# Layer 2's query, key and two gate projections as six seven-product pairs

**Profile.** How to read it: one execution, slowest core, us unless ns; L and a number is a source line. 1 busy time by engine, 2 the same in 40 slices (tenths; PEclk the granted TensorE clock), 3 DMA queues, 4 the chain that set the end, 5 groups by cost and what they waited for, 6 DMA issues and landing times.

```text
span 1567.5 us, 28363 instructions
## 1 busy us (share of the span) xinstructions
PE 1537.4 (98%) x10796; PEld 1443.8 (92%) x10796; DVE 889.9 (57%) x1718; ACT 617.5 (39%) x1350; POOL 600.1 (38%) x679
## 2 busy tenths in 40 slices
PE   8999999999999999999999999999999999999998
PEld 7999999899999999999998668999999999977897
DVE  7966557676676767675766554004574421189414
ACT  7533223444444444444444443012231221289421
POOL 2644324233433433334332524540222323189622
PEclk9999999999999999999999999999999999999999
DMA  4233322111111121111125977669844223444233
GB/s 177 95 108 108 115 76 73 31 51 45 55 45 45 45 59 47 42 48 45 46 94 179 340 249 253 217 220 321 295 171 160 98 72 121 169 138 137 87 136 122
DMA packets 107978, 193.31 MB, mean 123 GB/s; under 512 B 10450, under 2 KB 70499, under 8 KB 107555
## 3 DMA queue, kind: packets, MB, share of 16 engines
q1 hardware_dynamic: 96260, 153.98, 29.8%
q10 hardware_dynamic: 6208, 21.26, 3.5%
q0 software_dynamic: 5376, 16.26, 2.8%
HBM read 137.36 MB, written 56.18 MB: 123 GB/s over the span
## 4 chain that ended last, share of the span: by engine, by line
PE 87%; DVE 3%; SPq 2%; DMA 1%; issue 1%; ACT 1%; POOL 1%; DVEq 0%
PE ps L129 11%; PE ps L2738 11%; PE ps L1375 9%; PE ps L892 7%; PE ps L1443 7%; PE ps L809 6%; PE ps L2978 4%; PE ps L1427 4%; PE ps L1381 3%; PE ps L1388 3%; PE ps L1410 2%; PE ps L1411 2%; PE ps L1412 2%; PE ps L1414 2%; PE ps L1413 2%; PE ps L3415 2%
## 5 line engine op out<-in xcount | busy, mean ns | idle before, releaser
L1070 POOL TENSOR_SCALAR b_prob<-b_prob,b_share 128x896 f32<-128x896 f32 (+7 forms) x128 | 96.9, 759 | 301.4 <-DVE b_share L1290 300.2
L2406 POOL CAST w_hi_d<-w_raw_d 128x1024 fp32r<-128x1024 f32 x32 | 35.6, 1112 | 271.2 <-PE ps L129 107.2
L1166 ACT ACTIVATE b_pth<-ps 128x512 fp32r<-128x512 f32 (+1 forms) x160 | 86.2, 555 | 90.7 <-PE ps L1427 82.2
L1158 ACT ACTIVATE b_prob<-ps,b_least 128x896 f32<-128x896 f32 (+7 forms) x128 | 94.9, 744 | 57.7 <-DVE b_least L1282 57.3
L1282 DVE CUSTOM_DVE_ANT_0 ps<-ps,b_mask 128x896 f32<-128x896 f32 (+7 forms) x128 | 97.4, 761 | 29.5 <-PE ps L1414 27.9
L1295 DVE TENSOR_TENSOR b_ptl<-ps,b_pth 128x512 fp32r<-128x512 f32 (+1 forms) x160 | 99.2, 633 | 22.2 <-ACT b_pth L1166 21.3
L1375 PE MATMUL ps<-cqh,b_w_hi 128*128 128x344 f32 x300 | 97.2, 324 | 0.3 <-DVE b_ql L1220 0.3
L1375 PE MATMUL ps<-cql,b_w_hi 128*128 128x344 f32 x300 | 96.2, 321 | 0.0
L1375 PE MATMUL ps<-cqh,b_w_lo 128*128 128x344 f32 x300 | 95.9, 320 | 0.0
L1443 PE MATMUL ps<-b_pth,b_vh 128*128 128x256 f32 x320 | 91.4, 286 | 2.0 <-DVE b_ov L1306 1.8
L1443 PE MATMUL ps<-b_pth,b_vl 128*128 128x256 f32 x320 | 89.7, 280 | 0.0
(11 more groups left out here) (433 smaller groups left out, 4720.6 us busy)
## 6 DMA issues: line engine op xcount, KB each, us to landing
w_raw_d<-in_w_tiles SPq DMA_DIRECT2D x38, 512.0 KB, 4.2
c_pages<-in_cache_pages SPq DMA_DIRECT2D x80, 160.0 KB, 4.0
gate_scratch<-a_stage ACTq DMA_DIRECT2D x16, 512.0 KB, 2.6
o_scratch<-b_ov POOLq DMA_DIRECT2D x64, 128.0 KB, 2.6
q_scratch<-f_qst ACTq DMA_DIRECT2D x16, 512.0 KB, 3.6
s_q<-q_scratch SPq DMA_DIRECT2D x32, 256.0 KB, 3.9
b_gate<-gate_scratch SPq DMA_DIRECT2D x60, 128.0 KB, 2.7
c_pages<-in_cache_pages POOLq DMA_DIRECT2D x48, 160.0 KB, 4.5
```

Of the source, the lines that this page charges most:

```text
L1070: nc.gpsimd.tensor_scalar(prob[:, n % 4, 0:keys], prob[:, n % 4, 0:keys], share[:, n % 4:n % 4 + 1], 1.0, ALU.mult, ALU.mult).then_inc(nor ...
```

**Timings so far.**

| | before |
|---|---|
| median of three runs | 1569.19 us |
| profiled execution: time / span | 1569.18 / 1567.5 us |
| granted TensorE clock | 0.999 |
| TensorE (PE) busy | 1537.4 us, 98% |
| VectorE (DVE) busy | 889.9 us, 57% |
| ScalarE (ACT) busy | 617.5 us, 39% |
| GpSimd (POOL) busy | 600.1 us, 38% |
| chain that ended last: share on PE | 87% |
| rate of all DMA over the span | 123 GB/s |

**Computes.**

```python
D_MODEL = 1024; SWA_Q = 1024; SWA_KV = 256; SWA_IN = 2 * SWA_Q + 2 * SWA_KV
def swa_project(h, w_in):
    b, s = h.shape[:2]
    z = h @ w_in
    q = z[..., :SWA_Q].reshape(b, s, SWA_KV_HEADS, SWA_GROUP, SWA_HEAD_DIM)
    k = z[..., SWA_Q:SWA_Q + SWA_KV].reshape(b, s, SWA_KV_HEADS, SWA_HEAD_DIM)
    v = z[..., SWA_Q + SWA_KV:SWA_Q + 2 * SWA_KV].reshape(b, s, SWA_KV_HEADS, SWA_HEAD_DIM)
    gate = z[..., SWA_Q + 2 * SWA_KV:]
    return q, k, v, gate

def reference(...):
    ...
        ap = rmsnorm(hp, pre_norm[i])
        a_s = rmsnorm(hs, pre_norm[i])
        ...
            q, k, v, gate = swa_project(ap, swa_w_in[l])
            o = swa_prompt_attention(q, k, v, swa_sinks[l])
            mp = gated_out(o, gate, swa_w_o[l])
```

**Modification.** Eight query tiles, two key tiles and gate tiles 3 and 4 are computed in six pairs. A pair splits the contraction and the columns into halves, and takes seven products (4 contraction steps, 3 part products, 2 chunks of 258 columns) in place of eight. Sums of the inputs (`t_sum`) are made once, sums of the weights (`s_buf`) once a pair, and `join` adds the products into the pair's two result rows. Gates 0, 1 and 2 run as plain tiles ahead of the pairs, gates 5, 6 and 7 behind them, the last with the samples' scores. The queries' parts have one staging buffer (`qst`) in place of two; the split weights go through five places. Functions that layer 1 has in the same form (`in_two`, `source`, `moving`) are left out of the diff below, as are the numbers of the semaphores.

```diff
-    qst = at("f_qst", [P, 2, 2, TOK], 167040, R32)
-    qtmp = at("f_qtmp", [P, 2, TOK], 183552)
+    stage = at("f_stage", [P, 2, TOK], 131904)
+    qst = at("f_qst", [P, 2, TOK], 191808, R32)
     gate = at("f_gate", [P, 2, TOK], 191808)
+    quarter = KH * HALF * 4
+    t_hi_at, t_lo_at = {1: 90624, 2: 115392, 3: 167040 + quarter, 4: 149952}, {1: 90624 + quarter, 2: 115392 + quarter,
+                                                                               3: 167040, 4: 149952 + quarter}
+    t_hi = {n: at(f"f_t{n}_hi", [P, KH, HALF], o, R32) for n, o in t_hi_at.items()}
+    t_lo = {n: at(f"f_t{n}_lo", [P, KH, HALF], o, R32) for n, o in t_lo_at.items()}
+    t_sum = {n: at(f"f_t{n}_sum", [P, KH, HALF], o) for n, o in t_lo_at.items()}
+    ring_at = (183552, 187648, 200064, 204160, 107136)
+    ring = [(at(f"f_p{i}_hi", [P, KH * P], o, R32), at(f"f_p{i}_lo", [P, KH * P], o + 2048, R32)) for i, o in enumerate(ring_at)]
+    second = at("f_p_hi", [P, KH * P], 146368, R32), at("f_p_lo", [P, KH * P], 111232, R32)
...
+    STD = (0, 1, 2, 5, 6, 7)
+    n_tiles = first_f + len(STD) + 2
+    clear_at = first_f + 3
+    PAIRS = (("g", 3), ("g", 4)), (("q", 0), ("q", 1)), (("q", 2), ("q", 3)), (("q", 4), ("q", 5)), (("q", 6), ("q", 7)), (("k", 0), ("k", 1))
+    n_products = N_PROD * len(PAIRS)
+    last_pair = len(PAIRS) - 1
+    BANKS = (6, 4, 0, 2)
+    SLOTS = (0, 1, 0, 0, 1, 0)
+    GATE_BUF = (0, 1, 0, 0, 1, 0, 1, 0)
+    front_tile = {"q": 0, "k": NQ, "v": NQ + 2, "g": NQ + 4}
+    early, late = slice(0, HALF), slice(HALF, TOK)
+    upper, lower = slice(0, KH), slice(KH, KT)
...
+        split_done(sp, first_f + 2)
+        load_pair(0)
+        sp.wait_ge(w.used, first_f + 3)
+        load_pair(1)
+        for p in range(2, len(PAIRS)):
+            sp.wait_ge(p_split, N_PROD * (p - 1))
+            load_pair(p)
+        sp.wait_ge(p_split, N_PROD * last_pair)
+        load(first_f + 3)
+        load(first_f + 4)
+        sp.wait_ge(p_done, n_products)
...
+                for q in range(n_products):
+                    pool.wait_ge(p_rounded, q + 1)
+                    hi, lo = product_parts(q)
+                    nc.gpsimd.tensor_tensor(lo[:], source(q), hi[:].bitcast(F32), ALU.subtract).then_inc(p_split, 1)
...
+        act.wait_ge(h_out, 32 * KT)
+        act.wait_ge(x_lo, 2 * KT)
+        for k in range(KH + 1):
+            x_gain(k)
         root(of_last, 7, slice(0, 5), f_totals, 2, f_rooted)
+        for k in range(KH + 1, KT):
+            x_gain(k)
...
+        def product_high(q):
+            if q >= n_products:
+                return
+            p, name = q // N_PROD, PRODUCTS[q % N_PROD]
+            if name in ("p1", "p2", "p4"):
+                act.wait_ge(raw_in[p % 2], 32 * (p // 2 + 1))
+            else:
+                act.wait_ge(w_summed, 4 * p + SUM_NO[{"p5": 1, "p6": 2, "p7": 3, "p3": 4}[name]])
+            if q >= 2:
+                act.wait_ge(t_summed, 4)
+            if q >= 6:
+                act.wait_ge(p_done, q - 4)
+            nc.scalar.activation(product_parts(q)[0][:], source(q), ACT.Copy).then_inc(p_rounded, 1)
+
+        def query_high(j):
+            v = j % 2
+            if j:
+                act.wait_ge(q_out[(j - 1) % 2], 32 * ((j + 1) // 2))
+            nc.scalar.activation(g.q_s[:, j, :], stage[:, v, SEQ:TOK], ACT.Copy, scale=SWA_SCALE).then_inc(q_kept, 1)
             for ab in range(2):
                 r = slice(ab * 64, ab * 64 + 64)
-                nc.scalar.activation(qst[r, u, ab, :], qtmp[r, u, :], ACT.Copy, scale=-SWA_SCALE).then_inc(q_hi, 1)
+                nc.scalar.activation(qst[r, ab, :], stage[r, v, :], ACT.Copy, scale=-SWA_SCALE).then_inc(q_hi, 1)
+
+        def query_store(j):
             act.wait_ge(q_lo, 2 * j + 2)
             for ab in range(2):
-                nc.scalar.dma_start(g.q_dram[2 * j + ab], qst[:, u, ab, 0:SEQ].bitcast(F32)).then_inc(q_out[u], 16)
-
-        for j in range(NQ):
-            query(j)
-        for j in range(2):
...
+        product_high(0), product_high(1)
+        std_gate(0)
+        std_gate(1)
+        t_high(1), t_high(2)
+        product_high(2)
+        t_high(3)
+        product_high(3)
+        t_high(4)
+        std_gate(2)
+        for p in range(len(PAIRS)):
+            for i in range(N_PROD):
+                if i == 0:
+                    act.wait_ge(p_done, N_PROD * p + 1)
+                    if p:
+                        act.wait_ge(joined, join_no(p - 1, "u2"))
+                    nc.scalar.activation(in_two(p1[:]), product_psum(N_PROD * p), ACT.Copy).then_inc(p1_kept, 1)
+                product_high(N_PROD * p + i + 4)
+                if i == 0 and p:
+                    act.wait_ge(joined, join_no(p - 1, "c21_scaled"))
+                    result(PAIRS[p - 1][1])
+                if i == 2 and p and PAIRS[p - 1][1][0] == "q":
+                    query_store(PAIRS[p - 1][1][1])
+                if i == 5:
+                    act.wait_ge(joined, join_no(p, "c12_scaled"))
+                    result(PAIRS[p][0])
+                if i == 6 and PAIRS[p][0][0] == "q":
+                    query_store(PAIRS[p][0][1])
+        act.wait_ge(joined, join_no(last_pair, "c21_scaled"))
+        result(PAIRS[last_pair][1])
...
+        def t_add(n):
+            if n in (2, 4):
+                dve.wait_ge(t_summed, n - 1)
+            if n <= 2:
+                dve.wait_ge(x_gained, KH * n)
+            one, other = {1: (h1[:, upper, late], h1[:, upper, early]), 3: (h1[:, lower, late], h1[:, upper, late]),
+                          2: (h1[:, lower, late], t_sum[1][:]), 4: (h1[:, lower, early], t_sum[2][:])}[n]
+            nc.vector.tensor_tensor(t_sum[n][:], one, other, ALU.subtract).then_inc(t_summed, 1)
+
+        def t_low(n):
+            dve.wait_ge(t_rounded, n)
+            dve.wait_ge(t_summed, 4)
+            nc.vector.tensor_tensor(t_lo[n][:], t_sum[n][:], t_hi[n][:].bitcast(F32), ALU.subtract).then_inc(t_split, 1)
+
+        def weight_sums(p, of):
+            if p >= len(PAIRS):
+                return
+            dve.wait_ge(raw_in[p % 2], 32 * (p // 2 + 1))
+            for n in of:
+                if p == 0:
+                    dve.wait_ge(w.used, first_f + (2 if n <= 2 else 3))
+                else:
+                    dve.wait_ge(p_split, N_PROD * (p - 1) + 1 + PRODUCTS.index({1: "p5", 2: "p6", 3: "p7", 4: "p3"}[n]))
+                if n in (2, 4):
+                    dve.wait_ge(w_summed, 4 * p + SUM_NO[n] - 1)
+                one, other, op = {1: (raw_of_pair(p, 1, 1), raw_of_pair(p, 1, 2), ALU.add),
+                                  2: (s_buf[1], raw_of_pair(p, 0, 1), ALU.subtract),
+                                  3: (raw_of_pair(p, 0, 1), raw_of_pair(p, 1, 1), ALU.subtract),
+                                  4: (raw_of_pair(p, 0, 2), s_buf[2], ALU.subtract)}[n]
+                nc.vector.tensor_tensor(s_buf[n], one, other, op).then_inc(w_summed, 1)
+
         def query_low(j):
-            u = j % 2
             for ab in range(2):
                 r, other = slice(ab * 64, ab * 64 + 64), slice(64 - ab * 64, 128 - ab * 64)
                 dve.wait_ge(q_hi, 2 * j + ab + 1)
-                nc.vector.scalar_tensor_tensor(out=qst[other, u, ab, :], in0=qtmp[r, u, :], scalar=-SWA_SCALE,
-                                               in1=qst[r, u, ab, :].bitcast(F32), op0=ALU.mult,
+                if j:
+                    dve.wait_ge(q_out[(j - 1) % 2], 32 * ((j + 1) // 2))
+                nc.vector.scalar_tensor_tensor(out=qst[other, ab, :], in0=stage[r, j % 2, :], scalar=-SWA_SCALE,
+                                               in1=qst[r, ab, :].bitcast(F32), op0=ALU.mult,
                                                op1=ALU.subtract).then_inc(q_lo, 1)
 
...
+            c11, c12, c21, c22 = stage[:, 0, early], stage[:, 0, late], stage[:, 1, early], stage[:, 1, late]
+            if p:
+                result_low(PAIRS[p - 1][1])
+            done("p2")
+            dve.wait_ge(p1_kept, p + 1)
+            free(0)
+            add(c11, p1[:], "p2")
+            made_here("c11")
+            scaled_by(c11, early)
+            weight_sums(p + 1, (1, 2, 4))
+            done("p6")
+            free(1)
+            add(u2[:], p1[:], "p6")
+            made_here("u2")
+            add(c22, u2[:], "p5")
+            made_here("u4")
+            add(c12, c22, "p3")
+            made_here("c12")
+            scaled_by(c12, late)
+            weight_sums(p + 1, (3,))
+            done("p7")
+            add(c22, c22, "p7")
+            made_here("c22")
+            scaled_by(c22, late)
+            add(c21, u2[:], "p7")
+            result_low(PAIRS[p][0])
+            done("p4")
+            made_here("u3")
+            add(c21, c21, "p4")
+            made_here("c21")
+            scaled_by(c21, early)
+
+        t_add(1)
+        dve.wait_ge(made, 3)
+        scale(0), scale(1)
+        weight_sums(0, (1, 2))
+        t_add(2), t_add(3), t_add(4)
```

(142 more changed lines are left out.)

149 lines of the change are left out of this document (90 added, 59 removed).

**Estimate beforehand.** TensorE was taken to bound the stage, busy all 48 us between 1172 and 1220 us at full clock. The terms -15.6 + 9.4 + 5 + 1 = -0.2 us gave 1568 us, 80% range 1558 to 1576.

**Effect.** Run time went up by 1.1%.

The changed kernel takes 1586.75 us (median of four runs, 1584.14 to 1588.72), the kernel before 1568.8 us in the same comparison. The ratio is 1.0108, with a 95% interval of 1.0095 to 1.0122: about 17 us slower.

The account below looks back on a forecast made before the run.

Parts of the forecast that it names:

- The saving: Six pairs on TensorE: each removes 2.6 us from the path, 20.0 us against 22.6 for two tiles, 15.6 us in all.
- The query pairs: Four query pairs: the first keeps its 20 us, the next three lose about 2.2, 3.6 and 3.6 us, 9.4 together.
- ring: Query pairs: from one first low part to the next, 5.7 us store wait, 6.2 low parts, 11.7 other VectorE work: 23.6 us.
- The start: First joins: VectorE's sums and low parts come before them, third, sixth and seventh products wait; taken as 5 us lost.
- The end: Samples' scores: the last key's parts reach them about 1 us late.
- The clock: TensorE's stage: read at full clock between 1172 and 1220 us; the sum has no term for a lower clock.
- The way to slower that was named: VectorE's operations lengthen under GpSimd's splits, each query pair takes 25 us, kernel ends at 1578 us; slower had chance 0.13.
- the 18.9 of 20 us: Query pairs: VectorE's busy time before any wait, 12.7 us as in layer 1 plus four low parts of 1.55 us.

**Why the prediction was wrong.**

The forecast was 1568 us, within 0.5%, from four terms: 15.6 us saved by seven products for eight, 9.4 us lost in the query pairs, 5 us at the start, 1 us at the end. The kernel became about 17 us slower, 1586.75 us. The main cause is that the change moves the bound of this stage from TensorE to VectorE: TensorE, always busy there before, waits 21.5 us for it, and works another 17.9 us at half clock in or behind these waits. With most of the queries' low parts left out, VectorE's order at the start changed and the samples' scores moved behind the wait for the keys, the kernel took 1560.8 us, ratio 0.9945.

- **The saving was right, a little oversized.** Where TensorE does not wait, a pair takes 20.2 us (20.3 in one run) against the 22.6 us of two plain tiles: six pairs save some 14.4 us, not 15.6.
- **The account of the traces.** The six pairs take 142.8 us, 22.8 more than six times 20 and 7.2 more than the twelve plain tiles did. The stretch behind them takes 49.0 us against 40.2, and the pairs begin 0.6 us later: 7.2 + 8.8 + 0.6 = 16.6 us, where the profiled spans (1583.9 and 1567.5) differ by 16.4. By cause, pairs and last stretch are 6 x 20.2 + 40.2 us of work, 21.5 us of waits and about 8.9 us lost to the low clock (half of 17.9): 191.8 us, which is what they took.
- **The query pairs: right mechanism, undersized.** The forecast had a ring (a closed round of waits) of 23.6 us through VectorE, the store from the only staging buffer, and ScalarE. The trace has 23.3 us in the first two rounds. Four pairs lose 0.4, 2.3, 3.3 and 6.6 us, 12.6 in place of 9.4. The excess is in the fourth: its round took 24.3 us, as the store landed 1 us later, and its wait of 3.9 us is followed by matmuls at half clock. With the store taken off the ring (other bytes stored in place of the first query tile of each pair) the kernel took 1577.8 us, with the low parts cut to 64 of 1,032 columns 1575.4 us.
- **The start: 9.9 us, not 5.** The forecast named the products that wait (the third, the sixth and the seventh) and took 5 us for them without a sum. It left out what VectorE's fixed order puts in front of their banks. Three weight sums of 1.6 to 1.8 us stand before the join that frees the last product's bank, and the scaling of a plain gate, which frees the third product's, comes after the four input sums, a low part and a weight sum. With only this order changed, pair 0 (the gates) took 24.2 us instead of 29.9 and the kernel 1579.1 us.
- **The end: 8.8 us, not 1. This was the step most in error.** The forecast said only that the last key's parts reach the samples' scores about 1 us late, and gave no sum for it. TensorE waits 6.7 us for them, with one plain tile in front, and the 5.9 us of work behind the wait run at half clock. The four parts start 10.4 us after the last product; 5.0 us of this are the first key's low parts, which stand ahead of the last join in VectorE's order. They take 7.76 us together, where four at the 1.23 us of the kernel before would take 4.9, since GpSimd splits the next two weight tiles in the same microseconds:

The changed kernel's timeline on VectorE, then on GpSimd:

```profile
1324.92 7.76 DVE L2904 TENSOR_TENSOR k<-f_stage,k 64x1032 fp32r<-64x1032 f32 x4 [2.57 <-ACT k L2625]
```

```profile
1326.19 2.11 POOL L2493 CAST w_hi_d<-w_raw_d 128x1024 fp32r<-128x1024 f32 x1 [11.37 <-PE ps L129]
1328.38 3.21 POOL L2495 TENSOR_TENSOR w_lo_d<-w_raw_d,w_hi_d 128x1024 fp32r<-128x1024 f32 x1
1331.54 2.04 POOL L2493 CAST f_wv_hi<-w_raw_d 128x1024 fp32r<-128x1024 f32 x1
```

With the samples' scores moved one tile back, which takes this wait away, the kernel took 1577.1 us. Another order, with the last join ahead of the first key's low parts, was not tried.

- **The clock was put at nothing, and what it costs is only in part known.** The granted clock falls to half, 1.2 of 2.4 GHz, behind or within the waits of 2.4, 3.8, 3.9 and 6.7 us, and TensorE loses about 8.9 us of its work by it. With TensorE kept busy in the waits the clock held through the pairs, two of which were 3.9 us shorter together, and the kernel took 1583.8 us, 3 us less, at the edge of what the runs can tell; in that run the last key's low parts took 10.43 us in place of 7.76, so it sets no upper bound. With the scores moved one tile back, 10.2 us at the low clock lay in work that waited for nothing, and cost about 5 us.
- **The way to slower that was named** (VectorE's operations lengthen under GpSimd's splits, and every query pair takes 25 us) holds in part: the last key's low parts are longer (7.76 us for 4.9), but the queries' are not (1.47 us on average against 1.55 before), and only the fourth query pair takes over 25 us.

What stays open: the single profiles differ by up to 5.6 us in where this stage begins, so what each place is worth in the kernel's time is known to a few us only. The store taken off the ring, for one, gave 9.0 us by the medians and 4.9 us by the stage's own length. A second staging buffer, the direct cure for the ring, was not tried: the neighbouring memory holds the input sums and the product parts until the last pair.

**What to carry to other kernels.**

Before you trade multiplications for additions on an engine that is busy all the time, write down the longest ring through the helper engines for one round, with its buffer and store waits, and compare it with the new, shorter round: at a busy share of 95%, as the 18.9 of 20 us counted here for VectorE, the helper has no room for a single wait. Then price the two ends apart from the steady state, because there the helper has its set-up work or its last results alone on the path; in-order engines make the order of small operations around a bank's release worth several microseconds. The saving of a faster form is real only where the trace shows the bound engine without waits, as the gate pairs of layer 1 did and layer 2's query pairs did not.

**What the runs showed of the hardware that was not expected.**

The same VectorE operation has two prices here, by what GpSimd does at the time. One stretch of the changed kernel, VectorE first and then GpSimd:

```profile
1210.05 1.78 DVE L2887 TENSOR_TENSOR f_sums<-f_pair_raw 128x512 f32<-128x512 f32 x1
1211.93 1.59 DVE L2887 TENSOR_TENSOR f_sums<-f_sums,f_pair_raw 128x512 f32<-128x512 f32 x1
1213.62 0.69 DVE L2887 TENSOR_TENSOR f_sums<-f_pair_raw,f_sums 128x512 f32<-128x512 f32 x1
1216.52 0.69 DVE L2922 TENSOR_TENSOR f_u<-f_p,ps 128x516 f32<-128x516 f32 x1 [2.21 <-PE ps L3115]
1217.25 0.69 DVE L2922 TENSOR_TENSOR f_stage<-f_u,ps 128x516 f32<-128x516 f32 x1
```

```profile
1209.53 1.75 POOL L2502 TENSOR_TENSOR f_p_lo<-f_pair_raw,f_p_hi 128x512 fp32r<-128x512 f32 x1
1211.53 1.44 POOL L2502 TENSOR_TENSOR f_p_lo<-f_pair_raw,f_p_hi 128x512 fp32r<-128x512 f32 x1 [0.25 <-ACT f_p_hi L2604]
...
1217.31 1.30 POOL L2502 TENSOR_TENSOR f_p_lo<-f_sums,f_p_hi 128x512 fp32r<-128x512 f32 x1 [1.58 <-ACT f_p_hi L2604]
```

A weight sum, whose two inputs lie in SBUF, takes 0.69 us alone and 1.6 to 1.8 us when a split runs beside it; a join with one input in PSUM takes 0.69 us with a split beside it (1217.25) and without. Between 1171 and 1364 us, the 16 weight sums that GpSimd's work covered for over 60% of their time average 1.67 us and the 6 that it covered for under 0.05 us 0.69 us, while joins average 0.69 us in both cases. Who starts first matters: the key's low part that starts at 1326.17, just before GpSimd's cast of 1326.19, takes its 1.23 us though it is covered for all of it, and the cast takes 2.11 us in place of 1.04; the next two, started under a cast or a split, take 1.96 and 3.26 us. The Trainium skill, page "SBUF — State Buffer", section "SBUF: two separate sides", says that VectorE operations with two SBUF inputs and GpSimd contend for one pair of ports, which is an exclusive lock for the whole instruction; the trace agrees, with 1.67 against 0.69 us. So small two-input operations can cost over twice as much on VectorE as a quiet stretch suggests, and an operation that reads PSUM is the cheap one.

The other surprise was that time at the low clock has no single price. In the changed kernel it takes about 8.9 us of TensorE's work. With TensorE kept busy in its waits two pairs gained 3.9 us together, but the kernel only 3 us, as the wait for the keys grew. With the samples' scores moved, 10.2 us at half clock lay in work with no wait behind it, and about 5 us were lost outright. A low granted clock behind a wait is a sign that TensorE was not the bound just before; that a later wait for VectorE swallows part of it is an argument here, and no run shows it alone. Nor does the length of the wait tell whether the clock will fall: it held behind waits of 1.8 and 2.9 us in the query pairs, and fell behind one of 2.4 us at the start and, with the scores moved, behind one of 1.8 us.
